# A hybrid encoder layer: the order of inputs, roundings and taps around the up-projection

## The chip, the cores and the metric

The kernel runs on one core of a Trainium2 chip. The metric is the device time of one execution in microseconds (us); lower is better. Five engines with instruction queues of their own work side by side: PE (TensorE, the matmuls; PEld is its weight load), DVE (VectorE), ACT (ScalarE), POOL (GpSimd) and SP (SyncE, which here only issues DMAs). Each engine works through its list in order, and semaphores tie the lists together.

## The reference

One inference step of one layer, over 2048 prompt tokens and 64 sample tokens (2112 columns), model width 1024, feed-forward width 2816. All in float32.

```
xn = rmsnorm(x, g_attn_pre)
A  = latent attention(xn)          # block-causal
B  = sliding-window attention(xn)
x  = x + rmsnorm(concat(A, B) @ w_out, g_attn_post)
u  = rmsnorm(x, g_ffn_pre) @ w_up                  # 1024 -> 2 x 2816
c  = conv_b + sum over k of ext[:, k:k+t] * conv_w[k]   # causal, width 3
gate, val = split(c)
x  = x + rmsnorm((gelu(gate) * val) @ w_down, g_ffn_post)
```

## The kernel before

The kernel has three stages, each a function: input projection, attention, and `mix_and_ffn` (L1846), which the change touches and which holds the output projection, the up-projection and the down-projection. Float32 matmuls are made from rounded parts: an operand is split by ACT (a rounding copy, "high") and DVE (the rest, "low"), and three products high x high, high x low, low x high are summed.

**Output projection.** Five blocks of 424 tokens (the last has 416), eight tiles `out_chunk(b, j)` each, 24 matmuls a tile (L2471). Its weights come in eight tiles of 512 KB through two raw buffers: `load_out(c)` (SP, L2147) waits until tile c - 2 is split, ACT rounds it (L2580), DVE makes the low part (L2880). `load_a(b)` brings the attention output of a block, which ACT rounds at L2623. `load_x(b)` (L2143) brings the residual x of a block, which DVE reads when it adds the normed output (L2896). ACT empties each PSUM tile (L2588 square, L2596 copy). Normed activations go to DRAM by `keep_xn` (SP, L2159), which waits for DVE's normalisation.

**Up-projection.** 44 "quads" in two token groups: quads 0 to 21 take the first 1056 token columns, quads 22 to 43 the other 1056. One quad makes a gate tile and a value tile of 128 features by seven products i = 0 to 6 in place of eight (a Strassen-like scheme); each product is 24 pairs of matmuls of 264 columns (L2533) on one of the token operands B11, T2, T3, T1, T4, B21, B22, in that order. B11, B21, B22 are loaded; T1 to T4 are sums that DVE makes (L2955 to L2966) of raw tokens, loaded by `load_left` (L2165, L2167) and `load_right` (L2173). ACT rounds them (`x_round`, L2672), DVE makes low parts (L2973). Weights get the same treatment (`up_weights`: ACT L2639, L2641; DVE sums and low parts). Within a quad DVE mixes the PSUM results: `mix_first` (L3021, after product 1), `mix_second`, `mix_lower_right`, `mix_lower_left` (L3054, after product 4), `mix_upper_right` (L3062, after product 6). Then ACT makes the first convolution tap (`tap(q, g)`, L2734 to L2743; g = 1 the value half, which waits for `mix_lower_left`), DVE the other two (L3069, L3072), ACT the gelu, DVE the product with the gate, and SP stores it.

PE waits for these at fixed products; of those, `mix_first` is wanted ahead of product 4, and the mix of the quad before ahead of products 0 to 2.

**Late norms.** The residuals and norms of output blocks 3 and 4 are not done in the output projection but inside quads: in quads 1 to 4 and 6 to 9 DVE adds two residual tiles a quad (`late_residual`), ACT squares them (`late_square`, L2762), POOL sums the squares. In quads 0, 6 and 12 PE sums over partitions after product 4 and ACT takes the root (`late_invert`, L2611), and product 0 of the next quad waits for it, because both use one PSUM bank:

```
if i == 0 and q - 1 in LATE_NORM:
    pe.wait_ge(rms_made, LATE_NO + LATE_NORM.index(q - 1) + 1)
```

**The turn.** Between quads 21 and 22 all seven token operands are replaced. SP loads them piece by piece as products of quad 21 set buffers free; DVE goes through sums and low parts in a written order (`change_of_groups`). The rounded weights of quads 22 and 23 (`BACK`) were made once for the first group, kept in DRAM, and are fetched back with `fetch_weights` (L2201 to L2204) in two parts: part 0 for products 0 to 2, part 1 (2048 KB) for products 3 to 6 of the quad.

**Down-projection.** Five blocks, eight tiles each (L2554); the low parts of the first block's rows are `h_low` (DVE, L3103).

Of the kernel before, what the change touches and what calls it, by code (L numbers as in the profile page):

```python
# [52 lines left out]
KF = D_FF // P  # L53
# [1792 lines left out]
def mix_and_ffn(nc, d, mix, attend, old_sems):  # L1846
# [5 lines left out]
    with ExitStack() as ctx:  # L1852
# [276 lines left out]
        def _(sp):  # L2129
# [9 lines left out]
            def load_x(b):  # L2139
                col, n = cols(b)  # L2140
                if b >= 2:
                    sp.wait_ge(xn_out[b % 2], 32 * (b // 2))
                sp.dma_start(xo[b % 2][:, :, 0:n], d["x"][:, :, col:col + n]).then_inc(x_in[b % 2], 16)  # L2143

            def load_out(c):
                sp.wait_ge(w_split, c - 1)
                sp.dma_start(w_raw[:, c % 2, 0:KD], d["w_out"][c]).then_inc(w_in[c % 2], 16)  # L2147
# [69 lines left out]
            load_a(1)  # L2217
            sp.dma_start(eps_col[:], d["eps"]).then_inc(const_in, 16)
            sp.dma_start(gains[:], d["gains"]).then_inc(const_in, 16)
            load_x(0)  # L2220
            for c in range(6, KD):
                load_out(c)
            sp.dma_start(conv_w[:], d["conv_w"]).then_inc(const_in, 16)
            sp.dma_start(conv_b[:], d["conv_b"]).then_inc(const_in, 16)
            sp.dma_start(halo_s[:], d["conv_state"]).then_inc(const_in, 16)
# [14 lines left out]
                    sp.dma_start(d["yo_scr"][b - LAST + 1][:, of, 0:n], yo[b % 2][:, of, 0:n]).then_inc(yo_out, 16)  # L2240

            sp.wait_ge(chunk_done, KD * LAST)
            load_left(0, B11, 0, 0)
            keep_xn(LAST - 2, 1)
            sp.wait_ge(xn_out[0], 64)
            load_right(0, T3, 1, 0)
            load_right(0, T2, 2, 1)
# [57 lines left out]
            for q in range(QUADS):  # L2305
                nxt, turn, last = q + 2 < QUADS, q == KF - 1, q == QUADS - 1
                if last:
                    sp.wait_ge(h_out, stores_of_h(KF))
                    load_down(0)
                for t in late_x1(q):  # L2310
                    late_first(t)
                for t in late_xn(q):
                    late_second(t)
                sp.wait_ge(chunk_done, product(q, 0))
                if nxt:
                    load_weights(q + 2, A11)
                if turn:
                    for p in range(2):
                        sp.wait_ge(late_out[p], 16 * 2 * KD)
                    load_left(1, B11, 0, 0)  # L2320
                if last:
                    load_h(0, 0)
                if turn or last:
                    sp.wait_ge(chunk_done, product(q, 1))
                if turn:
                    load_right(1, T2, 2, 1)
                if last:
                    load_h(0, 1)
                sp.wait_ge(chunk_done, product(q, 2))
                if nxt:  # L2330
                    load_weights(q + 2, A21)
                if turn:
                    load_right(1, T3, 1, 0)
                if q + 2 == BACK[0]:
                    fetch_weights(q + 2, 0)
                if last:
                    for g in range(2, 5):
                        load_h(0, g)
                    load_down(1)
                if 1 <= q < KF:  # L2340
                    keep_h(q - 1)
                sp.wait_ge(chunk_done, product(q, 3))
                if last:
                    load_h(0, 5)
                sp.wait_ge(chunk_done, product(q, 4))
                if nxt:
                    load_weights(q + 2, A22)
                if turn:
                    load_left(1, T4, 3, 1)
                if q > KF + 2:  # L2350
                    keep_h(q - 1)
                sp.wait_ge(chunk_done, product(q, 5))
                if nxt:
                    load_weights(q + 2, A12)
                if turn:
                    load_left(1, B21, 5, 1)
                if q + 1 in (KEPT, KEPT + 1):
                    keep_weights(q + 1)
                for t in late_x1(q):
                    late_first_out(t)  # L2360
                for t in late_xn(q):
                    late_second_out(t)
                sp.wait_ge(chunk_done, product(q, 6))
                if turn:
                    load_right(1, B22, 4, 1)
                if q + 2 == BACK[0]:
                    fetch_weights(q + 2, 1)
                if q + 2 == BACK[1]:
                    fetch_weights(q + 2, 0)
                    fetch_weights(q + 2, 1)  # L2370
                if KF <= q <= KF + 2:
                    keep_h(q - 1)
# [202 lines left out]
        def _(act):  # L2575
# [98 lines left out]
            for b in range(BLOCKS):  # L2674
                for j in range(KD):
                    if b == 0 and j < KD - 2:
                        if j == 0:
                            act.wait_ge(chunk_done, 1)
                        out_weights(j + 2)
                    out_tile(b, j)  # L2680
                    if b and j == 0:
                        invert(2 * b - 2, cols(b - 1)[1])
                    if 0 < b < LAST and j == 6:
                        invert(2 * b - 1, cols(b - 1)[1])
                    for t in (2 * j - 2, 2 * j - 1) if 0 < b < LAST and 1 <= j <= 4 else ():
                        res_square(b - 1, t)
                    for k in splits_at(j) if b < LAST else ():
                        att(b + 1, k)
                    if b == LAST and j == 2:
                        x_round(0, B11)  # L2690
                    if b == LAST and j == 3:
                        up_weights(0, 0)
                        up_weights(0, 1)
                    if b == LAST and j == 4:
                        x_round(0, T2)
                    if b == LAST and j == 5:
                        x_round(0, T3)
                    if b == LAST and j == 6:
                        x_round(0, T1)
                        x_round(0, T4)  # L2700
# [75 lines left out]
            for q in range(QUADS):  # L2776
# [24 lines left out]
                    gelu(q - 1)  # L2801
                if q == 0:
                    x_round(0, B22)
                if q in LATE_NORM:
                    late_invert(LATE_NORM.index(q))
                for t in late_x1(q):
                    late_square(t)
                if q == KF - 1:
                    x_round(1, B11)
                if q < KF:  # L2810
                    tap(q, 1)

            def down_weights(c):
                half = c % 2
# [60 lines left out]
        def _(dve):  # L2875
# [183 lines left out]
            def mix_upper_right(q):  # L3059
                dve.wait_ge(chunk_done, product(q, 6))  # L3060
                dve.wait_ge(mixed, 5 * q + 4)
                dve.tensor_tensor(right(0, q), pair[slots_of(q)[3]], right(0, q), ALU.add).then_inc(mixed, 1)  # L3062
# [124 lines left out]
                next_quad(q)  # L3187
            for k in range(3):
                h_low(0, k)
            mix_upper_right(QUADS - 1)  # L3190
            for k in range(3, HALF):
                h_low(0, k)
            down_weights(1)
            for k in range(HALF, KF):
                h_low(0, k)

            def final(b, j):
                n = cols(b)[1]
# [234 lines left out]
```

## Time and profile before

| what | value |
|---|---|
| median of 3 runs | 2635.36 us (2635.35, 2635.36, 2637.81) |
| the profiled execution | 2632.94 us, span 2631.1 us |
| granted TensorE clock, mean | 0.986 |
| PE busy | 2544.0 us (97%) |
| PEld busy | 2347.8 us (89%) |
| DVE busy | 1924.6 us (73%) |
| ACT busy | 1289.3 us (49%) |
| POOL busy | 474.5 us (18%) |
| DMA | 382.12 MB, mean 145 GB/s |

The span runs from the first to the last instruction of one profiled execution. Busy time is time in which an engine executes; the clock is the share of full TensorE speed that was granted. In rows of the timeline a bracket such as [3.52 <-DVE mf_rounded L2880] says how long the engine had stood idle before the row, and which instruction or transfer ended that idle time.

### The profile page before, as it was taken

How to read it: one execution, taken by the hardware profiler on the slowest of the kernel's cores; microseconds unless marked ns; L12 is line 12 of the kernel's file. 1: busy time of each engine (PE TensorE's matmuls, PEld its weight loads, DVE VectorE, ACT ScalarE, POOL GpSimd, SP SyncE). 2: the span in 40 equal slices, each digit the busy share in tenths (PEclk: the TensorE clock that was granted, in tenths of full speed). 3: DMA queues.
4: the chain of work that ended last, by engine and by line, in shares of the span. 5: the costliest groups of instructions: out<-in, count | busy, mean ns of one | idle time of the engine just before them, and what ended most of it. 6: DMA issues, size and time to landing. Idle time of an engine off the chain costs nothing. (4 is left out here: it accounts for less than half of the span.)

```text
span 2631.1 us, 42786 instructions
## 1 busy us (share of the span) xinstructions
PE 2544.0 (97%) x15721; PEld 2347.8 (89%) x15721; DVE 1924.6 (73%) x2629; ACT 1289.3 (49%) x2477; POOL 474.5 (18%) x367
## 2 busy tenths in 40 slices
PE   8999978899999999999999999999999999999997
PEld 7999955577777779999999999899999999999997
DVE  6877668787877864978888887988887755455454
ACT  5444258576767773454444443544444534334242
POOL 1111041243444434440010000000000011111111
PEclk9999989899999999999999999999999999999999
DMA  7666556544444424556443335322222454654633
GB/s 217 229 223 226 197 181 173 106 86 82 83 83 78 82 90 156 172 187 235 159 133 104 115 111 199 137 86 78 74 77 87 148 196 139 244 175 171 237 132 120
DMA packets 225556, 382.12 MB, mean 145 GB/s; under 512 B 57285, under 2 KB 162469, under 8 KB 223525
## 3 DMA queue, kind: packets, MB, share of 16 engines
q1 hardware_dynamic: 225348, 379.44, 46.6%
q8 instruction: 120, 1.97, 0.3%
q14 instruction: 88, 0.71, 0.1%
HBM read 272.84 MB, written 107.30 MB: 144 GB/s over the span
## 5 line engine op out<-in xcount | busy, mean ns | idle before, releaser
L2533 PE MATMUL mf_ps<-mf_rounded,mix_rest_rounded 128*128 128x264 f32 x4752 | 675.3, 285 | 0.8 <-DVE mf_area L3021 0.8
L2533 PEld LDWEIGHTS mf_ps<-mf_rounded,mix_rest_rounded 128*128 128x128 f32 x4752 | 618.8, 189 | 2.1 <-DVE mf_area L3021 1.0
L2554 PE MATMUL mf_ps<-mf_rounded,mix_rest_rounded 128*128 128x424 f32 (+1 forms) x2616 | 505.2, 354 | 0.7 <-DVE mf_rounded L3103 0.7
L2554 PEld LDWEIGHTS mf_ps<-mf_rounded,mix_rest_rounded 128*128 128x128 f32 x2616 | 491.0, 188 | 12.9 <-issue 1.3
L3098 DVE TENSOR_TENSOR mix_rest_rounded<-mf_area,mix_rest_rounded 128x1408 fp32r<-128x1408 f32 x80 | 129.8, 1623 | 245.4 <-ACT mix_rest_rounded L2820 245.4
L2533 PE MATMUL mf_ps<-mf_rounded,mf_rounded 128*128 128x264 f32 x1584 | 280.7, 286 | 11.2 <-DVE room_rounded L2973 6.4
L2820 ACT ACTIVATE mix_rest_rounded<-mf_area 128x1408 fp32r<-128x1408 f32 x80 | 110.5, 1381 | 306.9 <-PE mf_ps L2554 306.9
L1643 PE MATMUL at_ps<-ahead_q,ahead_k 96*128 96x512 f32 (+8 forms) x1008 | 258.7, 365 | 0.3 <-DMA ahead_q<-la_turned_top 0.3
L1700 ACT ACTIVATE la_prob<-at_ps 128x512 f32<-128x512 f32 (+1 forms) x336 | 175.5, 522 | 153.1 <-PE at_ps L1643 141.3
L2433 POOL TENSOR_TENSOR mf_area<-mf_area 128x424 f32<-128x424 f32 (+1 forms) x97 | 160.4, 1654 | 493.3 <-ACT mf_area L2588 374.7
L2533 PEld LDWEIGHTS mf_ps<-mf_rounded,mf_rounded 128*128 128x128 f32 x1584 | 228.7, 189 | 13.1 <-issue 6.6
L1743 DVE TENSOR_REDUCE la_part<-at_ps 128x1 f32<-128x512 f32 (+4 forms) x328 | 188.7, 594 | 60.2 <-PE at_ps L1629 57.9
L1643 PEld LDWEIGHTS at_ps<-ahead_q,ahead_k 96*128 96x128 f32 (+2 forms) x1008 | 180.3, 192 | 37.4 <-DMA ahead_q<-la_turned_top 0.4
L1441 DVE TENSOR_TENSOR la_low<-la_prob,la_high 128x512 fp32r<-128x512 f32 (+3 forms) x227 | 154.6, 688 | 34.3 <-ACT la_high L1701 30.7
L1701 ACT ACTIVATE la_high<-at_ps 128x512 fp32r<-128x512 f32 (+1 forms) x336 | 174.2, 518 | 0.0
L1441 POOL TENSOR_TENSOR la_low<-la_prob,la_high 128x512 fp32r<-128x512 f32 (+3 forms) x109 | 123.9, 1137 | 270.1 <-ACT la_high L1701 242.3
L778 PE MATMUL pi_acc<-pi_x_hi,pi_w_hi 128*128 128x424 f32 (+1 forms) x400 | 147.3, 368 | 11.1 <-DVE pi_x_lo L555 8.2
L778 PE MATMUL pi_acc<-pi_x_lo,pi_w_hi 128*128 128x424 f32 (+1 forms) x400 | 143.0, 357 | 0.0
L778 PE MATMUL pi_acc<-pi_x_hi,pi_w_lo 128*128 128x424 f32 (+1 forms) x400 | 142.7, 357 | 0.0
L3069 DVE SCALAR_TENSOR_TENSOR mf_area<-mf_area,mf_conv_w 128x1056 f32<-128x1056 f32 (+1 forms) x88 | 116.5, 1324 | 30.8 <-ACT mf_area L2743 30.7
L2430 POOL COPY mf_area<-room 128x424 f32<-128x424 f32 x1 | 1.5, 1519 | 720.2 <-ACT room L2588 720.2
L1629 PE MATMUL at_ps<-ahead_k,ahead_q 112*128 112x512 f32 (+4 forms) x328 | 120.4, 388 | 10.7 <-DVE la_part L1743 10.4
(249 smaller groups left out, 4610.1 us busy)
## 6 DMA issues: line engine op xcount, KB each, us to landing
mf_area<-in_w_down SPq DMA_DIRECT2D x80, 704.0 KB, 4.1
mix_rest<-in_w_up SPq DMA_DIRECT2D x168, 256.0 KB, 2.8
pi_w_raw<-in_w_in SPq DMA_DIRECT2D x49, 512.0 KB, 6.4
h_scr<-mf_area SPq DMA_DIRECT2D x22, 528.0 KB, 3.6
h_scr<-mf_area SPq DMA_DIRECT2D x22, 496.0 KB, 3.4
mf_area<-h_scr SPq DMA_DIRECT2D x8, 1060.0 KB, 6.8
la_rec_all<-inv_scr SPq DMA_DIRECT2D x32, 256.0 KB
ahead_k<-kn_scr SPq DMA_DIRECT2D x28, 280.0 KB, 5.0
```

What stands on the lines that cost most here:

```text
L778: mm = pe.matmul(acc[:, g, 0:n], w[:, s, k], x[:, par, k, 0:n], start=(k == 0 and m == 0), stop=(k == KD - 1 and m == 2))
L1441: eng.tensor_tensor(low[0:keys, x % RING, off:n], prob[0:keys, x % RAWS, off:n], high[0:keys, x % RING, off:n].bitcast(F32), ALU.subtract) ...
L1629: pe.matmul(sx[0:rows, (NCH * p + first_chunk[pos] + m) % 2, 0:n], q[0:MR, p, 0, q0:q0 + rows], k[0:MR, p, 0, c0:c0 + n], start=True, stop ...
L1643: mm = pe.matmul(out, k[0:rows, p, a, c0:c0 + keys], q[0:rows, p, b, n0 + off:n0 + n], start=(term == 0), stop=(term == 2))
L1700: act.activation(prob[0:keys, x % RAWS, off:n], sc[0:keys, x % 4, off:n], ACT.Exp, scale=MLA_SCALE)
L1701: act.activation(high[0:keys, x % RING, off:n], sc[0:keys, x % 4, off:n], ACT.Exp, scale=MLA_SCALE).then_inc(exp_done, 1)
L1743: dve.tensor_reduce(part[0:rows, parity(p, pos), t, slot:slot + 1], sx[0:rows, bank, 0:n], AX_X, ALU.max).then_inc(sx_free, 1)
L2433: pool.tensor_tensor(ss[kind][:, 0:n], tile[:, 0:n], ss[kind][:, 0:n], ALU.add).then_inc(sq_added, 1)
L2533: mm = pe.matmul(pair[slots[i]][:, e], w[:, k], x[:, e * HB:(e + 1) * HB], start=(k == 0 and m == 0 and i < 5), stop=(k == KH - 1 and m == 2),
L2554: mm = pe.matmul(acc[:, t % 2, 0:n], w[:, half, k], x(b, kk)[:, 0:n], start=(kk == 0 and e == 0), stop=(kk == KF - 1 and e == 2))
L3069: dve.scalar_tensor_tensor(out=cv[g][:, 0:n], in0=u[g][:, 1:1 + n], scalar=conv_w[:, 1, tile:tile + 1], in1=cv[g][:, 0:n], op0=ALU.mult, o ...
L3098: dve.tensor_tensor(w_lo[:, half], wd_raw[half], w_hi[:, half].bitcast(F32), ALU.subtract).then_inc(w_split, 1)
```

## The change

Six edits, all in `mix_and_ffn`:

1. SP: `load_x(0)` moves behind `load_out(6)` and `load_out(7)`.
2. SP: the second half of `keep_xn` of block 2 moves ahead of the first load of B11 tokens.
3. SP: part 1 of the kept weights of quad 22 is fetched in quad 21 after the T4 tokens (behind product 4), and no longer in quad 20 behind product 6.
4. ACT: `up_weights(0, 0)` and `(0, 1)` come behind the evacuation of output tile (4, 4) instead of (4, 3).
5. ACT, every quad of the first group: `tap(q, 1)` (and in quad 21 the rounding of the new B11) comes ahead of `late_invert` and the late squares.
6. DVE: the last `mix_upper_right` comes behind all `h_low` of the first block.

```
-            load_x(0)
             for c in range(6, KD):
                 load_out(c)
+            load_x(0)
...
+            keep_xn(LAST - 2, 1)
             load_left(0, B11, 0, 0)
-            keep_xn(LAST - 2, 1)
             sp.wait_ge(xn_out[0], 64)
             load_right(0, T3, 1, 0)
...
                 if turn:
                     load_left(1, T4, 3, 1)
+                    fetch_weights(BACK[0], 1)
...
                 sp.wait_ge(chunk_done, product(q, 6))
                 if turn:
                     load_right(1, B22, 4, 1)
-                if q + 2 == BACK[0]:
-                    fetch_weights(q + 2, 1)
                 if q + 2 == BACK[1]:
                     fetch_weights(q + 2, 0)
                     fetch_weights(q + 2, 1)
...
-                    if b == LAST and j == 3:
+                    if b == LAST and j == 4:
                         up_weights(0, 0)
                         up_weights(0, 1)
-                    if b == LAST and j == 4:
                         x_round(0, T2)
...
+                if q == KF - 1:
+                    x_round(1, B11)
+                if q < KF:
+                    tap(q, 1)
                 if q in LATE_NORM:
                     late_invert(LATE_NORM.index(q))
                 for t in late_x1(q):
                     late_square(t)
-                if q == KF - 1:
-                    x_round(1, B11)
-                if q < KF:
-                    tap(q, 1)
...
             for k in range(3):
                 h_low(0, k)
-            mix_upper_right(QUADS - 1)
             for k in range(3, HALF):
                 h_low(0, k)
             down_weights(1)
             for k in range(HALF, KF):
                 h_low(0, k)
+            mix_upper_right(QUADS - 1)
```

## Rows read from the trace of the kernel before

**Rows 1.** Waits of PE, output projection to down-projection: total us, times, longest.
```profile
PE mf_ps L2533 <- DVE mf_area L3062: 4.8, 8, 1.5
```

**Rows 2.** Timeline, output block 0: start us, us, engine, line, operation [idle before].
```profile
988.01 18.79 PE L2471 MATMUL mf_ps<-mix_rest_rounded,mf_rounded 128*128 128x424 f32 x96
...
1000.76 1.01 ACT L2623 ACTIVATE mf_rounded<-mf_area 128x424 fp32r<-128x424 f32 x2 [2.21 <-DMA mf_area<-att_scr]
...
1007.95 1.06 ACT L2580 ACTIVATE mf_rounded<-room 128x1024 fp32r<-128x1024 f32 x1 [6.18 <-DMA room<-in_w_out]
...
1010.32 12.25 PE L2471 MATMUL mf_ps<-mix_rest_rounded,mf_rounded 128*128 128x424 f32 x48 [3.52 <-DVE mf_rounded L2880]
...
1032.97 0.66 DVE L2896 SCALAR_TENSOR_TENSOR mf_area<-mf_area,mf_gains 128x424 f32<-128x424 f32 x1
```

**Rows 3.** Timeline, last output block and the prelude of quad 0.
```profile
1143.40 0.36 SPq L2159 DMA_DIRECT2D xn_scr<-mf_area  x1
...
1151.37 0.36 SPq L2173 DMA_DIRECT2D mf_area<-xn_scr  x1
...
1157.00 2.36 DVE L2955 TENSOR_TENSOR mf_area<-mf_area 128x2112 f32<-128x2112 f32 x1 [10.41 <-DMA mf_area<-xn_scr]
...
1164.85 1.49 ACT L2639 ACTIVATE mf_rounded<-mix_rest 128x1536 fp32r<-128x1536 f32 x1 [7.23 <-DVE mix_rest L2931]
...
1169.00 2.42 PE L2471 MATMUL mf_ps<-mix_rest_rounded,mf_rounded 128*128 128x416 f32 x8 [3.23 <-ACT mf_area L2596]
```

**Rows 4.** Timeline, the turn (quads 21 and 22).
```profile
1629.88 0.36 SPq L2173 DMA_DIRECT2D mf_area<-xn_scr  x1
...
1638.56 2.36 DVE L2955 TENSOR_TENSOR mf_area<-mf_area 128x2112 f32<-128x2112 f32 x1 [5.06 <-DMA mf_area<-xn_scr]
...
1651.89 0.56 PE L2533 MATMUL mf_ps<-mf_rounded,mf_rounded 128*128 128x264 f32 x1 [6.43 <-DVE room_rounded L2973]
```

**Rows 5.** Windows after three waits: length; busy PE, PEld, DVE, ACT, POOL; clock, DMA, GB/s.
```profile
1010.32:1016.30 5.98, 5.98 (x17) 5.68 (x18) 5.93 (x7) 3.95 (x8) 3.00 (x2) 0.50 0.00 0
1169.00:1173.30 4.30, 4.30 (x15) 4.15 (x15) 4.30 (x4) 4.30 (x9) 2.60 (x2) 0.60 0.01 4
1651.89:1658.10 6.21, 6.21 (x28) 6.21 (x29) 6.21 (x11) 6.21 (x12) 0.00 (x0) 0.51 0.79 333
```

**Rows 6.** Windows of quads: 0, 1, 2 to 5, 8 to 10, and 19.
```profile
1179.76:1202.03 22.27, 21.50 (x173) 21.25 (x172) 22.23 (x32) 10.30 (x16) 1.32 (x1) 1.00 0.65 223
1202.03:1223.48 21.45, 20.91 (x170) 20.57 (x169) 17.84 (x19) 9.80 (x12) 0.00 (x0) 1.00 0.39 128
1223.48:1309.89 86.41, 83.58 (x675) 82.17 (x673) 74.02 (x81) 39.02 (x55) 9.78 (x8) 1.00 0.57 207
1351.53:1415.64 64.11, 62.69 (x506) 61.67 (x505) 54.87 (x60) 29.59 (x42) 7.67 (x6) 1.00 0.37 122
1580.01:1600.46 20.45, 20.45 (x170) 20.45 (x169) 17.37 (x18) 8.53 (x11) 0.00 (x0) 1.00 0.37 120
```

**Rows 7.** Timeline of DVE, quads 2 and 3.
```profile
1249.00 1.32 DVE L3069 SCALAR_TENSOR_TENSOR mf_area<-mf_area,mf_conv_w 128x1056 f32<-128x1056 f32 x1 [2.12 <-ACT mf_area L2743]
```

**Rows 8.** DMA issues, turn and prelude: issues, KB each, median us to landing.
```profile
mix_rest_rounded<-up_keep SPq DMA_DIRECT2D x1, 2048.0 KB, 8.6
...
xn_scr<-mf_area SPq DMA_DIRECT2D x2, 848.0 KB, 6.3
```

**Rows 9.** Timeline, quad 0 and the start of quad 1.
```profile
1192.37 3.21 PE L2533 MATMUL mf_ps<-mf_rounded,mix_rest_rounded 128*128 128x264 f32 x24 [0.77 <-DVE mf_area L3021]
...
1197.06 0.59 ACT L2611 ACTIVATE mf_area<-mf_ps,mf_eps 128x416 f32<-128x416 f32 x1
...
1203.96 1.26 ACT L2743 ACTIVATE mf_area<-mf_area,mf_conv_b,mf_conv_w 128x1056 f32<-128x1056 f32 x1
```

**Rows 10.** Timeline, from the last quad into the down-projection.
```profile
2102.05 0.71 DVE L3062 TENSOR_TENSOR mf_area<-mf_ps,mf_area 128x528 f32<-128x528 f32 x1 [3.48 <-PE mf_ps L2533]
...
2109.03 6.62 PE L2554 MATMUL mf_ps<-mf_rounded,mix_rest_rounded 128*128 128x424 f32 x33 [0.66 <-DVE mf_rounded L3103]
```

## Prediction before the change was run

> **What bounds the kernel now.** I read the profile table first: TensorE is busy nearly the whole span, so a saving exists only where TensorE stands idle or runs at its lower clock. The waits of TensorE in the last stage come next. Counted in time, four places lead: the turn between the token groups, many short waits inside the up-projection quads, a late weight tile in the first block of the output projection, and a late evacuation in its last block [rows 1 to 4]. The windows view then gives the cost of each place, because a wait is followed by slow matmuls that the waits view does not count. After waits of 3.52, 3.23 and 6.43 us TensorE ran 5.98, 4.30 and 6.21 us at granted clocks of 0.50, 0.60 and 0.51, about its 1.2 GHz level [rows 2 to 5]. Lost by the clock alone: 5.98 x 0.50 = 3.0, 4.30 x 0.40 = 1.7, 6.21 x 0.49 = 3.0 us. The plain quad is my floor: 20.45 us at clock 1.00, or 2.92 per product [rows 6].
>
> **Inputs of the output projection (SP list, x block behind the last two weight tiles).** TensorE ends tiles 2 to 5 of block 0 at 988.01 + 18.79 = 1006.80 and starts tile 6 at 1010.32, after DVE's low part. ScalarE rounded that tile only at 1007.95, after 6.18 us of waiting for its DMA; the x block stands ahead of it in SP's list [rows 2]. Tiles 6 and 7 are 48 matmuls; at 18.79 / 96 = 0.196 us they would end at 1016.2, but end at 10.32 + 12.25 = 1022.6, so 6.4 us are lost, clock included. After the change: the second attention block lands at 1000.76; in the next 7.19 us the x block (1.7 MB) and the tile (0.5 MB) landed, so the tile alone needs some 1.7 us and lands near 1002.4. Rounding takes 1.06 and DVE was done 1.31 after that (1009.01 to 1010.32), so tile 6 is ready at 1004.8, before 1006.80. The x block then lands near 1010; its first reader runs at 1032.97 [rows 2], 20 us later, which hides the move. Gain 6.4, at least nothing (if the tile stays late), at most 6.4.
>
> **Taps ahead of late squares (ScalarE).** Quads 2 to 5 take 86.41 us instead of 4 x 20.45 = 81.80, and quads 8 to 10 take 64.11 instead of 61.35: 7.4 us over the floor [rows 6]. DVE is busy 74.02 / 4 = 18.5 us a quad there, less than 20.45, but stands 2.12 us at its convolution waiting for a tap of ScalarE [rows 7], which in the code stands behind the late squares, and those wait for DVE's own residuals. 18.5 + 2.1 and the smaller waits beside it exceed 20.45, so TensorE waits for DVE's last mix, 4.8 us in 8 waits [rows 1]. With the tap first, DVE needs about 19 us and the square's work, which nothing reads for several products, fits behind. I take the whole excess, 7.4; bounds are 0 and 7.4, with TensorE's idle time in the two windows (2.83 + 1.42 = 4.3) between them.
>
> **Kept weights behind the tokens (SP list).** At the turn the 2 MB fetch runs 8.6 us [rows 8], and the T3 tokens, issued at 1629.88, release DVE at 1638.56: 8.68 us. The same load in the prelude took 1151.37 to 1157.00, 5.63 us [rows 3, 4]. So DVE's chain of sums and low parts, unbroken from there to TensorE's release, starts 3.05 earlier. TensorE's wait of 6.43 shrinks to some 4, since product (22,0) also begins a little earlier. A wait that long still lowers the clock; I price the fall at the middle of the rows, (1.7 + 3.0) / 2 = 2.35, against 3.0 before. Gain 3.05 + 0.65 = 3.7. Bounds: 0 if the tokens land no sooner, 6.1 if the clock stays up. The fetch is now issued after product (21,4), near 1636 (product (22,0) ends at 1651.89 - 6.43 = 1645.46; three products earlier is 1636.7). At 8.6 us it lands at 1645, at double that at 1653; product (22,3), its first reader, is due at 1648.84 + 2 x 2.92 + 2.35 = 1657.0. The B21 and B22 tokens queued behind it serve products (22,5) and (22,6), 6 and 9 us later.
>
> **First quad: three edits that meet.** (a) keep_xn goes ahead of B11's load. It waits for DVE's norm, so its issue at 1143.40 does not move and B11's is what moves back; but it no longer shares the DMA engines. It needed 1151.37 - 1143.40 = 7.97; the median of the two halves, 6.3, puts the unshared first half at 4.6 [rows 3, 8]. That is 3.4 sooner; I take 3.3, with 0 as the other bound. B11, some 2 us later, is read together with T3 and lands by then. (b) Weight rounding behind evacuation (4,4): TensorE's 3.23 us wait and its slow stretch [rows 3, 5] vanish, because ScalarE no longer sits at L2639 behind DVE (7.23 us of waiting [rows 3]) with an evacuation queued behind it. But DVE is busy 22.23 of 22.27 us of quad 0 [rows 6], so it is what sets the next point: product (0,4) started at 1192.37 after DVE's first mix [rows 9] and moves only with DVE, to 1189.07. So edit (b) alone turns into a wait at (0,4). (c) The first late norm. Product (1,0) waits for late_invert(0), which now stands behind tap(0,1), which waits for DVE's mix_lower_left(0). Before, the inversion ran at 1197.06 and the tap ended at 1203.96 + 1.26 = 1205.22 [rows 9]. Now the tap ends at 1205.22 - 3.3 = 1201.92 and the inversion, 0.59 long, at 1202.5. Without it, (1,0) would start at 1189.07 + (1202.03 - 1192.37) = 1198.7. So a new wait of 3.8 us appears, as long as those that lowered the clock: 2.35 more. Quad 1 ends at 1202.5 + 20.45 + 2.35 = 1225.3, against 1223.48 [rows 6]: a loss of 1.8. Bounds: if the new wait did not hold TensorE at all, 1198.7 + 20.45 = 1219.2, a gain of 4.3; if (a) also gave nothing, a loss of 1.8 + 3.3 = 5.1. At quads 6 and 12 the same order holds, but there DVE is on time, the tap and inversion are some 2 us after the mix of product 4, and two products of 2.92 still lie ahead of the reader: nothing.
>
> The Trainium skill, "TensorE: Matmul & The Clock Gate", section "HAM oscillation — how this bites in real kernels", says that a TensorE that idles on a wait is throttled again and starts its next burst cold, so that each such wait costs more than its own length. The three stretches above agree (0.50, 0.60, 0.51), and by that rule the new wait at (1,0) costs 3.8 and half the slow stretch; read without it, the loss of 1.8 would be a gain of 0.5.
>
> **Last mix of the up-projection behind the low parts (DVE).** DVE stands 3.48 us for TensorE's last product before L3062, and the low parts queued behind it make TensorE wait 0.66 us in the first tile of the down-projection [rows 10]. With the mix behind all low parts this goes: 0.7. The mix then comes some 9 us later; what follows it (tap, gelu, product with the gate) feeds the down-projection's later rows, and costs one for one only beyond that cover. Bounds 0 and 0.7.
>
> **Sum.** -6.4 - 7.4 - 3.7 + 1.8 - 0.7 = -16.4. From the profiled execution's 2632.94 that gives 2616.5; the median of the runs is 2635.36, 2.42 above it, so 2619.0.
>
> **Rivals.**
> 1. The new wait at (1,0) does not lower the clock (-2.35: 2616.7), or does not come at all (-6.1: 2612.9), because DVE catches up further than its inputs. For it: the mixes are short. Against: DVE's full window in quad 0.
> 2. The turn gains nothing, since DMA is crowded there anyway and the tokens still take 8.7 us: 2622.7. For it: three token loads share the engines.
> 3. Quads 2 to 5 and 8 to 10 stay DVE-bound, the squares now delaying the next tap: the reorder does nothing, 2626.4.
> 4. The weight tile stays late, because SP issues it only when ScalarE and DVE free its buffer: 2625.4.
> 5. Slower: the kept weights, now issued at 1636 behind the tokens, land too late for product (22,3). Each us beyond 1657.0 costs one, for TensorE has no other work. From 11 us late it eats up what the rest gives (2630.1), from 21.6 us late (2640.6) the kernel is slower, at about 2641; that needs 42 us from issue to landing where the row has 8.6.
>
> **How the numbers follow.** Forecast as summed 0.50, own range 2616 to 2622; rival 1 0.22; rival 2 0.10; rival 3 0.05; rival 4 0.05; rival 5 0.08, of which 0.05 ends near no change and 0.03 slower. 2612 to 2624 holds the first three, 0.82. A change under 0.2% (5.3 us) can't be told from none here; all cases but rival 5 are faster by more, so 0.92, 0.05, 0.03.
>
> **What would show it.** In the profile after: no wait of TensorE at tile 6 of block 0, and clock 1.00 from there; no wait at (4,6); a wait near 2.4 us at product (0,4) and one near 3.8 us at (1,0), the second released by ScalarE's L2611 square root, with a half-clock stretch behind it; quads 2 to 5 and 8 to 10 near 20.45; a wait near 4 us at (22,1); no wait on low parts after the last quad. I am wrong if quads 2 to 5 keep their waits, or if (22,3) or (0,4) waits longer than said.

## The result, and the profile after

The changed kernel takes 2622.56 us (median of five runs, 2621.72 to 2623.10); the kernel before, run beside it, 2635.35. The ratio is 0.9957, 95% interval 0.9945 to 0.9968: 11.3 us faster (8.4 to 14.5); the two medians differ by 12.8. The profiled executions say the same, 2632.94 against 2621.72, 11.2 us. The forecast was 16.4 us. The direction was right, and the forecast gain too large: the median of 2622.56, and 2635.35 x 0.9957 = 2624.0 as well, lie above the forecast's own range of 2616 to 2622; the wider range, 2612 to 2624, ends there.

Below, "before" and "after" name the two kernels, product (q, i) is product i of quad q, and tile (b, j) is tile j of output block b. The profile accounts for those 11.2 us place by place. Windows of the kernel after (length; busy PE, PEld, DVE, ACT, POOL with counts; clock; DMA share; GB/s): from output tile (4,2) to quad 0; quad 0; quad 1; quads 2 to 5; quads 6 and 7; quads 8 to 10; quads 21 and 22; and the slow stretches behind product (0,4) and product (22,1).

```profile
1140.44:1167.77 27.33, 27.33 (x145) 26.92 (x145) 19.16 (x14) 16.77 (x30) 9.94 (x5) 1.00 0.81 298
1167.77:1196.95 29.18, 23.43 (x173) 22.83 (x173) 27.45 (x36) 13.69 (x23) 4.05 (x3) 0.94 0.54 183
1196.95:1219.02 22.07, 22.07 (x169) 22.07 (x169) 20.03 (x22) 11.18 (x15) 2.28 (x2) 0.92 0.33 112
1219.02:1302.35 83.33, 82.56 (x675) 81.98 (x674) 74.26 (x76) 35.72 (x49) 10.68 (x7) 1.00 0.60 213
1302.35:1344.65 42.30, 41.86 (x343) 41.68 (x342) 39.27 (x42) 22.51 (x31) 3.97 (x3) 1.00 0.39 132
1344.65:1406.01 61.36, 61.36 (x507) 61.36 (x506) 58.44 (x58) 27.40 (x38) 8.12 (x6) 1.00 0.36 124
1611.29:1662.02 50.73, 44.12 (x339) 43.76 (x337) 41.22 (x55) 22.34 (x41) 0.00 (x0) 0.90 0.75 274
1183.48:1188.03 4.55, 4.55 (x25) 4.55 (x26) 4.55 (x7) 4.55 (x6) 0.00 (x0) 0.62 0.00 0
1641.66:1647.80 6.14, 6.14 (x28) 6.14 (x29) 6.14 (x11) 6.14 (x12) 0.00 (x0) 0.50 1.05 436
```

Two windows of the kernel before that were not shown, tile (4,2) to quad 0, and quads 21 and 22:

```profile
1147.39:1179.76 32.37, 29.14 (x146) 28.36 (x146) 22.25 (x16) 18.45 (x33) 11.56 (x6) 0.95 0.71 256
1620.92:1672.24 51.32, 44.13 (x338) 43.77 (x337) 41.21 (x55) 22.34 (x41) 0.00 (x0) 0.90 0.73 271
```

Read against [rows 2, 6, 10], in us; the first line is from PE's timeline (978.73 to 1147.39 and 978.25 to 1140.44), and so is the last (2101.85 to 2115.57 and 2091.61 to 2104.32); quads 6 and 7 of the kernel before lie between two windows of [rows 6], 1309.89 to 1351.53:

| place | before | after | change | forecast |
|---|---|---|---|---|
| output projection up to tile (4,2) | 168.66 | 162.19 | -6.5 | -6.4 |
| tile (4,2) to the end of quad 1 | 76.09 | 78.58 | +2.5 | +1.8 |
| quads 2 to 5 | 86.41 | 83.33 | -3.1 | -4.6 |
| quads 6 and 7 | 41.64 | 42.30 | +0.7 | 0 |
| quads 8 to 10 | 64.11 | 61.36 | -2.75 | -2.8 |
| quads 21 and 22 (the turn) | 51.32 | 50.73 | -0.6 | -3.7 |
| first tile of the down-projection | 13.72 | 12.71 | -1.0 | -0.7 |

That is -10.75; the output projection also began 0.5 us earlier in this execution, which no edit explains. The largest miss is the turn.

The waits of PE from the output projection to the down-projection, kernel after (total us, times, longest):

```profile
PE mf_ps L2532 <- DVE room_rounded L2971: 7.0, 2, 6.4
PE mf_ps L2532 <- DVE mf_area L3019: 3.2, 2, 3.0
PE mf_ps L2532 <- ACT mf_area L2610: 2.7, 2, 2.2
PE mf_ps L2532 <- DVE mf_area L3060: 0.6, 1, 0.6
PE mf_ps L2532 <- DVE mf_rounded L2971: 0.2, 1, 0.2
```

The 4.8 us in 8 waits on the last mix of [rows 1] have shrunk to 0.6 in one. New are 3.0 on the first mix (L3019, product (0,4)) and 2.2 on the root (L2610, product (1,0)); the turn's wait stands where it stood, 6.4.

**Tile 6 of block 0.** ScalarE now rounds the tile at 1003.21 instead of 1007.95 [rows 2], and PE runs 144 matmuls of tiles 2 to 7 through. Timeline, kernel after:

```profile
987.53 28.06 PE L2470 MATMUL mf_ps<-mix_rest_rounded,mf_rounded 128*128 128x424 f32 x144
...
1003.21 1.06 ACT L2579 ACTIVATE mf_rounded<-room 128x1024 fp32r<-128x1024 f32 x1 [1.89 <-DMA room<-in_w_out]
```

**The turn.** Timeline of SP, DVE and PE, kernel after. The first row is the load of T2, the second that of T3, the third DVE's first sum.

```profile
1617.32 0.36 SPq L2173 DMA_DIRECT2D room<-xn_scr  x1
1620.24 0.36 SPq L2173 DMA_DIRECT2D mf_area<-xn_scr  x1
...
1628.32 2.36 DVE L2953 TENSOR_TENSOR mf_area<-mf_area 128x2112 f32<-128x2112 f32 x1 [4.45 <-DMA mf_area<-xn_scr]
...
1641.66 0.78 PE L2532 MATMUL mf_ps<-mf_rounded,mf_rounded 128*128 128x264 f32 x2 [6.45 <-DVE room_rounded L2971]
```

From issue to release T3 now takes 8.08 us, with no fetch in front of it; before it took 8.68 [rows 4]. The 5.63 us that the forecast carried over from the prelude [rows 3] did not come. The same kernel, profiled a second time (after_again):

```profile
1619.30 0.36 SPq L2173 DMA_DIRECT2D mf_area<-xn_scr  x1
...
1625.99 2.36 DVE L2953 TENSOR_TENSOR mf_area<-mf_area 128x2112 f32<-128x2112 f32 x1 [3.06 <-DMA mf_area<-xn_scr]
```

Here T3 took 6.69 us, and the wait at (22,1) was 5.45. In the six profiles with the fetch moved and T2 issued ahead of T3 it took 6.7 to 8.35, in the four with the fetch in front 8.7 to 9.3. Why one and the same order takes 6.7 or 8.1 us is not shown.

**First quad.** Timeline of SP, DVE, PE and ACT, kernel after:

```profile
1136.53 0.36 SPq L2159 DMA_DIRECT2D xn_scr<-mf_area  x1
...
1141.16 0.36 SPq L2173 DMA_DIRECT2D mf_area<-xn_scr  x1
...
1148.42 2.36 DVE L2953 TENSOR_TENSOR mf_area<-mf_area 128x2112 f32<-128x2112 f32 x1 [8.77 <-DMA mf_area<-xn_scr]
...
1183.48 4.71 PE L2532 MATMUL mf_ps<-mf_rounded,mix_rest_rounded 128*128 128x264 f32 x24 [3.02 <-DVE mf_area L3019]
...
1196.22 0.59 ACT L2610 ACTIVATE mf_area<-mf_ps,mf_eps 128x416 f32<-128x416 f32 x1
...
1196.95 0.52 PE L2532 MATMUL mf_ps<-room_rounded,mf_rounded 128*128 128x264 f32 x2 [2.22 <-ACT mf_area L2610]
```

T3 was issued 3.26 us sooner, counted from tile (4,2) (1151.37 - 1147.39 = 3.98 before, 1141.16 - 1140.44 = 0.72 after), as forecast; but it released DVE only 1.63 sooner (9.61 against 7.98), because the load itself now took 7.26 us instead of 5.63: the B11 load, now issued behind the store at 1136.93, landed only at 1144.22, so the two ran side by side for 3.1 us. In the kernels that issue B11 first (before, e3, e5, e6) T3 took 5.6 to 5.7 us here, in those that issue it behind the store 6.9 to 7.3; e13, which moves T3 itself, is left out.

**Quad 4.** It takes 21.7 us, the others beside it 20.45 to 20.7. Timeline of SP and ACT, kernel after: the late loads of quad 3, the store of the gated product, and the tap of quad 3.

```profile
1249.98 0.32 SPq L2273 DMA_DIRECT2D mf_area<-yo_scr  x1
...
1252.72 0.42 SPq L2300 DMA_DIRECT2D h_scr<-mf_area  x1
...
1260.79 0.20 ACT L2732 ACTIVATE mf_area<-mf_halo 128x2 f32<-128x2 f32 x1 [6.91 <-DMA h_scr<-mf_area]
```

The tap waits not for ScalarE's queue but for a store to land: the tap overwrites the buffer that the store of quad 2's result is read from.

### The profile page after: what moved, and what is told of

Read it like the earlier page. It is cut to its first block, busy times and chain, and to the rows that moved or that the text cites. A ratio compares the mean times of both kernels' runs of the same rounds, so it can differ in the third digit from the quotient of the medians.

```text
span 2619.8 us, 42787 instructions
## 1 busy us (share of the span) xinstructions
PE 2540.2 (97%) x15721; PEld 2345.2 (90%) x15721; DVE 1933.9 (74%) x2629; ACT 1289.3 (49%) x2477; POOL 481.8 (18%) x367
## 4 chain that ended last, share of the span: by engine, by line
PE 47%; DVE 2%; issue 1%; ACT 1%; POOL 1%; DMA 0%; DVEq 0%; ACTq 0%
PE mf_ps L2532 29%; PE mf_ps L2553 18%; POOL mf_area L2432 1%; ACT mf_rounded L2833 0%; DMA mf_area<-xn_scr 0%; DVE mf_area L3067 0%; ACT mix_rest_rounded L2818 0%; DVE mf_area L2889 0%; DVE mix_rest L3228 0%; PE mf_ps L2480 0%; DVE mix_rest L3236 0%; DVE mf_area L3052 0%; DVE mf_area L3070 0%; DVE mf_rounded L2971 0%; DVE mf_area L2964 0%
## 5 line engine op out<-in xcount | busy, mean ns | idle before, releaser
L2432 POOL TENSOR_TENSOR mf_area<-mf_area 128x424 f32<-128x424 f32 (+1 forms) x97 | 167.3, 1725 | 475.1 <-ACT mf_area L2587 363.7
L1441 DVE TENSOR_TENSOR la_low<-la_prob,la_high 128x512 fp32r<-128x512 f32 (+3 forms) x227 | 154.2, 686 | 34.3 <-ACT la_high L1701 30.6
```

The costliest lines, as they stand in the source:

```text
L1441: eng.tensor_tensor(low[0:keys, x % RING, off:n], prob[0:keys, x % RAWS, off:n], high[0:keys, x % RING, off:n].bitcast(F32), ALU.subtract) ...
L2432: pool.tensor_tensor(ss[kind][:, 0:n], tile[:, 0:n], ss[kind][:, 0:n], ALU.add).then_inc(sq_added, 1)
```

## The experiments

Times are medians; each ratio is against runs of the kernel before on the same chip.

| kernel | us | ratio to before, interval |
|---|---|---|
| after, run again | 2621.85 | 0.9956 (0.9942 to 0.9969) |
| e1_fetch_back | 2622.35 | 0.9962 (0.9949 to 0.9974) |
| e2_root_first | 2616.97 | 0.9939 (0.9922 to 0.9956) |
| e3_keep_back | 2623.96 | 0.9962 (0.9948 to 0.9976) |
| e4_weights_back | 2623.00 | 0.9957 (0.9940 to 0.9974) |
| e5_x_alone | 2627.59 | 0.9977 (0.9967 to 0.9986) |
| e6_taps_alone | 2633.96 | 0.9996 (0.9987 to 1.0006) |
| e10_sp_order | 2617.93 | 0.9943 (0.9926 to 0.9960) |
| e11_t3_first | 2617.57 | 0.9942 (0.9925 to 0.9958) |
| e12_three | 2615.93 | 0.9930 (0.9916 to 0.9943) |
| e13_early_t3 | 2615.69 | 0.9932 (0.9918 to 0.9946) |
| e14_mix_first | 2615.43 | 0.9930 (0.9916 to 0.9943) |

The medians tell differences of some 4 us; smaller ones are read from the windows, which don't carry what the earlier stages add. The windows vary too: from tile (4,2) to quad 2, where their code is the same, after, after_again, e1 and e11 took 78.6, 78.3, 78.3 and 76.9 us.

**e1_fetch_back: the fetch in quad 20 again.**

```
                     load_left(1, T4, 3, 1)
-                    fetch_weights(BACK[0], 1)
...
+                if q + 2 == BACK[0]:
+                    fetch_weights(q + 2, 1)
```

> The changed kernel with the fetch of the kept weights put back to quad 20 (edit 3 undone). Theory Q (the tokens queue behind one another, not behind the fetch: T3 was released 8.1 us after its issue with the fetch out of the way and 8.7 with it): undoing it costs about 0.6 us, the wait at product (22,1) stays near 6.4. Rival, the forecast's own price: it costs 3.7 us and the wait grows by 3.

Measured: quads 21 and 22 take 51.16 us, 0.4 more than after, and the wait at (22,1) is the same:

```profile
PE mf_ps L2533 <- DVE room_rounded L2972: 6.4, 1, 6.4
PE mf_ps L2533 <- DVE mf_rounded L2972: 1.2, 1, 1.2
```

Theory Q holds against the forecast's price. The equal wait hides a small gain: with the fetch in front, product (22,0) itself waits 0.8 to 1.4 us for B11's low part, so the start of (22,1) says more than the length of the wait. It comes 31.0 to 31.6 us after the start of quad 21 with the fetch in front and 29.0 to 30.6 with it moved. One profile is too few for the size, since the turn varies: the four kernels with the early fetch (before, e1, e5, e6) took 51.2 to 51.6 us for the two quads, the six with the fetch moved and T2 first (after twice, e2, e3, e4, e10) 48.8 to 50.75, on average 1.4 less. Edit 3 is worth some 1.4 us, not 3.7.

**e11_t3_first: T3 ahead of T2 at the turn.**

```
-                if turn:
-                    load_right(1, T2, 2, 1)
...
                     load_right(1, T3, 1, 0)
+                    load_right(1, T2, 2, 1)
```

> The changed kernel with the T3 tokens of the turn issued ahead of the T2 tokens (T2 waits for T3's buffer). Theory Q (T3 was late because T2 and B11 stood ahead of it in the DMA engines): T3 is released within 6 us of its issue in place of 8.1, DVE's chain starts 2 to 3 us sooner and the wait at product (22,1) falls from 6.45 to 4 or less, 2 to 4 us faster. Rival (one such load takes 8 us there whatever stands ahead, because the store of the gated product runs beside it): the wait stays at 6.4.

Measured, SP, DVE and PE of this kernel:

```profile
1617.73 0.36 SPq L2173 DMA_DIRECT2D mf_area<-xn_scr  x1
1618.14 0.50 SPq L2173 DMA_DIRECT2D room<-xn_scr  x1
...
1623.61 2.36 DVE L2952 TENSOR_TENSOR mf_area<-mf_area 128x2112 f32<-128x2112 f32 x1 [2.30 <-DMA mf_area<-xn_scr]
...
1636.94 0.74 PE L2531 MATMUL mf_ps<-mf_rounded,mf_rounded 128*128 128x264 f32 x2 [4.68 <-DVE room_rounded L2970]
```

T3, now first in line, is there 5.88 us after its issue, and the wait falls to 4.68, a little over the 4 expected. Quads 21 and 22 take 47.34 us, 3.4 less than after and 2.7 less than the average of the six, part of it a shorter slow stretch. So it was the T2 tokens ahead of it that held T3; B11 had just landed. The rival, that a load takes 8 us there whatever stands ahead, falls. The Trainium skill, "DMA: Bandwidth & Descriptors", section "Queues, rings and completion order", says that all DMAs of SP go through one row of rings and that each DMA engine consumes its ring in order. The runs agree: T3 took 6.7 to 8.35 us behind T2 and 5.7 to 5.9 ahead of it (e11 to e14).

**e2_root_first: the root ahead of the tap again, the squares still behind it.**

```
+                if q in LATE_NORM:
+                    late_invert(LATE_NORM.index(q))
                 if q == KF - 1:
                     x_round(1, B11)
                 if q < KF:
                     tap(q, 1)
-                if q in LATE_NORM:
-                    late_invert(LATE_NORM.index(q))
```

> The changed kernel with the root of the late norms put back ahead of the tap; the late squares stay behind it. Theory R (the wait of 2.2 us at product (1,0) is the root's place alone): that wait and the half-clock stretch behind it (quad 1 takes 22.07 instead of 20.45) go, 3.8 us faster, quads 0 and 1 together near 47.4 instead of 51.25. Rival, DVE sets the start of quad 1 too: under 1 us faster, and a wait on DVE's mix takes its place.

Measured: windows of quads 0, 1, and 6 and 7 of this kernel.

```profile
1165.93:1192.26 26.33, 22.95 (x174) 22.53 (x174) 26.26 (x35) 11.88 (x19) 3.83 (x3) 0.94 0.55 189
1192.26:1212.74 20.48, 20.48 (x170) 20.48 (x169) 16.87 (x18) 10.27 (x15) 0.00 (x0) 1.00 0.41 138
...
1297.07:1338.71 41.64, 41.64 (x342) 41.64 (x341) 38.61 (x42) 21.75 (x29) 2.58 (x3) 1.00 0.39 132
```

Quads 0 and 1 take 46.81 us instead of 51.25, quads 6 and 7 41.64 instead of 42.30. Theory R holds; with the root behind the tap, quad 6 pays too. By its median the kernel is 5 to 6 us faster than e1 and e4 on the same chip (2616.97 against 2622.35 and 2623.00). The slow clock of quad 1 goes with the wait.

**e6_taps_alone: edit 5 alone on the kernel before.** The diff is the tap hunk of the change.

> The kernel before with edit 5 alone (tap ahead of the root and of the late squares). Theory: the squares' part is worth about 5 us (quads 2 to 10), the root's part costs about 4 at product (1,0) with the slow clock behind it, so the sum is about 1 us faster, with a wait of some 3.8 us at (1,0) released by the root. Rival, the forecast's price for the taps without the root's: 7.4 us faster.

Measured: no change that the medians show, 0.9996 (0.9987 to 1.0006, which has room for the 1 us expected). PE waits of quads 0 to 12 in this kernel:

```profile
PE mf_ps L2533 <- ACT mf_area L2611: 4.1, 2, 3.6
PE mf_ps L2533 <- DVE mf_area L3021: 1.0, 2, 0.8
PE mf_ps L2533 <- DVE mf_area L3062: 0.7, 1, 0.7
```

The 3.6 us wait on the root at (1,0) is the one the forecast had worked out as 3.8. In windows: quads 0 and 1 cost 48.93 instead of 43.72 (+5.2), quads 2 to 10 save 5.0 net. One edit of two halves, one worth 5.6 us (quads 2 to 5 and 8 to 10) and one costing 5.8 (quads 0, 1, 6 and 7), adds up to nothing.

**e10_sp_order: SP's list around the kept weights, on e2_root_first.**

```
-                if nxt:
+                if nxt and q not in (KEPT, KEPT + 1):
                     load_weights(q + 2, A11)
...
                     keep_h(q - 1)
+                if q in (KEPT, KEPT + 1):
+                    load_weights(q + 2, A11)
...
-                if q + 1 in (KEPT, KEPT + 1):
-                    keep_weights(q + 1)
                 for t in late_x1(q):
                     late_first_out(t)
+                if q + 1 in (KEPT, KEPT + 1):
+                    keep_weights(q + 1)
```

> As e2_root_first, and in SP's list the late stores of quads 1 and 2 ahead of the keeping of weights, and in quads 2 and 3 the store of the gated product ahead of the load that waits for the kept weights. Theory H (what is left of quad 4's excess is a store of the gated product held up in SP's list and then behind 3.5 MB of kept weights, so that the next tap starts late): quad 4 falls from 22.2 us in e2_root_first to 21 or less, about 1.3 us faster than that kernel. Rival (DVE slowed by POOL's sums of squares): quad 4 keeps over 21.5.

Measured: the tap of quad 3 in e2_root_first, and then the same row and the window of quads 2 to 5 in e10_sp_order.

```profile
1255.51 0.20 ACT L2732 ACTIVATE mf_area<-mf_halo 128x2 f32<-128x2 f32 x1 [6.89 <-DMA h_scr<-mf_area]
```

```profile
1253.59 0.20 ACT L2734 ACTIVATE mf_area<-mf_halo 128x2 f32<-128x2 f32 x1 [4.17 <-DVE mf_area L3054]
```

```profile
1214.75:1296.56 81.81, 81.81 (x674) 81.81 (x673) 77.94 (x78) 37.30 (x53) 11.82 (x8) 1.00 0.61 222
```

The tap now waits only for the mix, and quads 2 to 5 run at the floor, 81.81 instead of 84.33 in e2_root_first. Theory H holds as a mechanism. POOL's sums are as many in both windows (8) and can't be the cause. In the other runs of the changed order, the later the store landed, the longer was quad 4, if not strictly: tap held 0.8 us, quad 4 20.5 (e11); 1.3 and 20.75 (e3); 1.7 and 21.1 (after_again); 2.7 and 22.2 (e2); 2.75 and 21.7 (after); 3.4 and 22.8 (e4). By the median this kernel is not faster than e2_root_first (2617.93 against 2616.97), so the 1.3 us expected are not shown in the time; its quad 0 took 1.35 us longer in the profile. That is the clock: the first 8.10 us behind the same wait at (0,4), 3.03 us in e2_root_first (first row) and 3.04 here (second row):

```profile
1181.40:1189.50 8.10, 8.09 (x54) 8.09 (x55) 8.10 (x12) 5.41 (x7) 0.00 (x0) 0.82 0.10 34
1181.90:1190.00 8.10, 8.06 (x41) 8.05 (x42) 8.10 (x12) 5.43 (x7) 0.00 (x0) 0.62 0.10 35
```

Lost by the clock: 8.10 x 0.18 = 1.5 and 8.10 x 0.38 = 3.1 us. Why the slow stretch lasted longer behind an equal wait is not shown.

**e3_keep_back and e4_weights_back: edits 2 and 4 undone, one at a time.**

```
-            keep_xn(LAST - 2, 1)
             load_left(0, B11, 0, 0)
+            keep_xn(LAST - 2, 1)
```

> The changed kernel with the B11 tokens loaded ahead of the second half of keep_xn again (edit 2 undone). Theory Q (the bytes ahead of T3 in the DMA engines stay the same, only their order changes): DVE's first sum starts 1.6 us later and quad 1 ends about 1.6 later. Rival, the forecast's price: 3.3 us later. Rival 2: no difference.

Measured: from tile (4,2) to quad 2 80.62 us, 2.0 more than after; DVE's first sum starts 10.22 after tile (4,2) instead of 7.98. Nearer to theory Q's 1.6 than to the forecast's 3.3. Over all profiles this sum starts 9.5 to 10.2 us after tile (4,2) with B11 first and 7.6 to 8.0 with the store first (e13 aside). DVE's first sum in this kernel:

```profile
1153.84 2.99 DVE L2953 TENSOR_TENSOR mf_area<-mf_area 128x2112 f32<-128x2112 f32 x1 [11.01 <-DMA mf_area<-xn_scr]
```

It also has a wait of 1.79 us for ScalarE at tile (4,7), and slow matmuls in the window behind it:

```profile
1168.40:1172.50 4.10, 4.10 (x14) 3.93 (x15) 4.10 (x3) 4.10 (x9) 4.10 (x1) 0.58 0.66 240
```

```
-                    if b == LAST and j == 4:
+                    if b == LAST and j == 3:
                         up_weights(0, 0)
                         up_weights(0, 1)
+                    if b == LAST and j == 4:
                         x_round(0, T2)
```

> The changed kernel with the rounding of quad 0's weights ahead of the evacuation of output tile (4,4) again (edit 4 undone). Theory V (DVE sets product (0,4), so whatever TensorE gains ahead of it is given back there): a wait near 3 us returns at output tile (4,6), the one at product (0,4) shrinks by as much, the end moves by less than 1 us. Rival: the edit is worth its own stall, 3.2 us and the slow clock behind it, 5 us slower.

Measured: from tile (4,2) to quad 2 78.44 us, 0.1 less than after. PE's waits in that stretch:

```profile
PE mf_ps L2532 <- DVE mf_area L3020: 2.5, 1, 2.5
PE mf_ps L2532 <- ACT mf_area L2610: 2.2, 1, 2.2
PE mf_ps L2470 <- ACT mf_area L2595: 1.0, 1, 1.0
```

Theory V holds: in this order edit 4 is worth nothing; with the root ahead of the tap, as in e2, it was not undone. The wait that returns at (4,6) is 1.0, not 3, since with edit 2 the weights come sooner; the 0.5 us within product (0,1) goes and (0,4) shrinks from 3.0 to 2.5.

**e5_x_alone: edit 1 alone on the kernel before.** The diff is the first hunk of the change.

> The kernel before with edit 1 alone (x block behind the last two weight tiles). Forecast: 6.4 us faster, no wait at tile 6 of block 0, the last output block starts 6.4 sooner, and nothing of it is given back later, since all later work shifts with it. Rival: part is given back in the first quad, whose DVE work is paced by transfers; under 4 us faster.

Measured: 6.2 us faster. The 3.3 us wait at (4,6) and all later ones stand as before; nothing is given back.

**e12_three, e13_early_t3, e14_mix_first, and the changed kernel again.** e12_three puts e2, e10 and e11 together. e13 adds an earlier T3 in the prelude, e14 the first mix of quad 0 ahead of three sums of weights:

```
+            sp.wait_ge(xn_out[0], 48)
             keep_xn(LAST - 2, 1)
             load_left(0, B11, 0, 0)
-            sp.wait_ge(xn_out[0], 64)
             load_right(0, T3, 1, 0)
+            sp.wait_ge(xn_out[0], 64)
             load_right(0, T2, 2, 1)
```

```
+                if q == 0:
+                    mix_first(q)
                 if more:
                     sums(q + 1, 0)
...
-                mix_first(q)
+                if q:
+                    mix_first(q)
```

> The changed kernel with three repairs together: the root ahead of the tap, T3 ahead of T2 at the turn, and the order of SP's list around the kept weights as in e10_sp_order. Theory (the three places are apart and DVE and DMA have room in between): the gains add, 4 to 5 for the root, 3.4 for the turn, up to 1.3 for quad 4: 8 to 9 us faster than the changed kernel, near 2614. Rival (what is gained early is given back at the turn, whose loads start at a product's end in any case): 5 us or less.

> As e12_three, and in the prelude the T3 tokens issued as soon as the first half of block 2's normed rows is in DRAM, in place of both halves. Theory Q (the load of T3 is paced by what stands ahead of it, and DVE's whole chain of quad 0 hangs on it): DVE's first sum starts about 2 us sooner, the wait at product (0,4) falls from 3.0 to about 1, the slow clock behind it goes: 2 to 4 us faster than e12_three. Rival (T2 then comes later and DVE waits for it at its second sum): no gain.

> As e12_three, and in quad 0 DVE's first mix ahead of the three sums of quad 1's weights. Theory D (the 3.03 us wait at product (0,4), the same in every run whatever the transfers did, is DVE's own chain from the low part of T2 to the first mix, and three sums of 0.68 us stand in it): the wait falls by 2.0 to about 1.0 and with it the half-clock stretch (1.8 us in e12_three); quad 0 from 26.45 to 22.5 to 24.5 us, 2 to 4 us faster. Rival (the sums come due right behind, and a wait on quad 1's weights or on product (0,5) takes its place): no gain.

> The changed kernel itself, beside the two others on one chip: about 2622, 0.43% under the kernel before; quad 4 may take anything from 20.5 to 22.8 us, as it did in the runs so far, if its excess hangs on when the store of the gated product lands.

Measured: e12_three is 5.9 us faster than the changed kernel run beside it (2615.93 against 2621.85; 0.9930 against 0.9956 of before), under the 8 to 9 expected and over the rival's 5. It beats both kernels. The changed kernel repeats its result; its quad 4 took 21.1 us this time and its turn 48.8. Against that profile the windows of e12 give 4.7 us for the root (tile (4,2) to quad 2 74.3 instead of 78.3, quads 6 and 7 41.6 instead of 42.3), 1.2 for the turn (47.6) and nothing for SP's order (quads 2 to 5 82.9 instead of 82.7). So e10's floor did not come again with the same order of SP: in e12 to e14 quads 2 to 5 took 82.8 to 83.3. In e12 and e13 no wait of PE above 0.1 us is left in them, quad 4 takes 20.7, and products 2 to 4 take 3.0 us each instead of 2.92; the cause is open.

e13 gives nothing by its median, and its stretch from tile (4,2) to quad 2 is 1.6 us longer than that of e12. The reason is not the rival's, for DVE stands 0.2 us at its second sum in both. In this edit the store of the second half also stands behind the new wait, and leaves 1.3 us later than in e12, counted from tile (4,2). SP and DVE of e13:

```profile
1139.21 1.10 SPq L2173 DMA_DIRECT2D mf_area<-xn_scr  x1
...
1150.17 2.36 DVE L2955 TENSOR_TENSOR mf_area<-mf_area 128x2112 f32<-128x2112 f32 x1 [10.10 <-DMA mf_area<-xn_scr]
```

Issued sooner, T3 takes 10.96 us, and DVE starts 9.31 after tile (4,2) against 7.66 in e12_three: the second half of the norm store, B11 and T3 stand in the same queue. From the issue of that store to DVE's start it is 11.9 us in e13 (from 1138.26) and 11.6 in e12 (1139.85 to 1151.42): issuing T3 earlier did not bring the bytes sooner. Theory Q was right in what paces the load and my use of it wrong.

e14 shows what the 3.0 us at (0,4) are. PE's waits in e14:

```profile
1182.76 3.18 PE L2533 MATMUL mf_ps<-mf_rounded,mix_rest_rounded 128*128 128x264 f32 x24 [1.10 <-DVE mf_area L3020]
1191.37 3.16 PE L2533 MATMUL mf_ps<-mf_rounded,mix_rest_rounded 128*128 128x264 f32 x24 [1.51 <-DVE mf_rounded L2972]
```

The wait falls from 3.04 to 1.10, as theory D says, and a new one of 1.51 us comes at product (0,6), with two of 0.5 and 0.4 in quads 1 and 2. Quads 0 to 2 take 25.14 + 21.41 + 21.25 = 67.80 us against 26.45 + 20.48 + 20.81 = 67.74 in e12_three. The rival holds for the sum: in e14 DVE is busy 25.07 of the 25.14 us of quad 0, so moving its work only moves the wait.

## Why the prediction was right or wrong, point by point

- **Inputs of the output projection: right.** -6.5 in the profile and -6.2 alone (e5), forecast -6.4. The late tile, its clock and the cover of the x block were as worked out.
- **Taps ahead of late squares: cause right, size too large.** Forecast 7.4, measured 5.8 for quads 2 to 5 and 8 to 10. Quads 8 to 10 went to the floor as forecast, with the root back in its place too (e2, 61.36 us). In quads 2 to 5 I put the whole excess on ScalarE's queue; part of it, 1.3 us in quad 4, was the tap's own wait for the store of the gated product, which SP issues late around the keeping of weights. That wait showed when the other one was gone; without it (e10) quads 2 to 5 took 81.81, the whole of the forecast, though not again in e12 to e14 (82.8 to 83.3).
- **The turn: the step that failed most.** Forecast -3.7, measured -0.6 in this profile and some -1.4 over all runs. The failing term is the 3.05 us by which T3 was to come sooner, carried over from "the same load in the prelude took ... 5.63 us". It compared a load with little ahead of it with one behind two others: moving the fetch brought T3 from 9.1 to 7.8 us on average, not to 5.63. The fetch was all but done when T3 was issued (issued at 1621.17, 8.6 us long, against 1629.88). Without it in front, B11 landed 2.9 us sooner after its issue, T2 1.5, T3 0.6: the loads are issued 2.9 us apart, at the ends of products, and each takes longer than that, so T2 holds T3 with or without the fetch. e1 and e11 show it. Rival 2 ("three token loads share the engines") had this mechanism, at a chance of 0.10; that its 2622.7 is the measured 2622.56 is luck, since other terms missed as well.
- **First quad: shape right, +2.5 for +1.8, and the near number partly luck.** The move of keep_xn brought DVE's first sum 1.6 to 2.2 us forward instead of 3.3, by the same mistake: T3 left 3.26 us sooner and landed 1.63 sooner. Product (0,4) came 1.9 sooner, counted from tile (4,2). Edit 4 was worth nothing, as argued (e4). Priced at nothing was the slow stretch behind (0,4), though the forecast had a wait of 2.4 us there: 3.02 us of waiting, then 4.55 us at clock 0.62, 4.55 x 0.38 = 1.7 us. The wait on the root came, 2.2 us instead of 3.8, because that slow stretch brought TensorE later to (1,0); e6, with 0.8 us of waiting at (0,4), had 3.6, and e11, with clock 0.63 over 8.10 us behind (0,4), had 1.07. So the forecast was too hopeful by 1.4 (DVE) and 1.7 (the stretch behind (0,4)), too gloomy by 1.6 (the wait) and 0.7 (the stretch behind it, below), and the four misses nearly cancel. "At quads 6 and 12 ... nothing" failed in quad 6: 0.44 us of waiting at (7,0), 0.6 in all (e2).
- **Last mix: right.** -1.0 for -0.7; no wait on the low parts is left.
- **The slow stretch behind the new wait at (1,0): came as forecast, size too large.** Forecast 2.35 from rows with longer waits; quad 1 ran at 0.92 and took 1.6 us over the floor.

The forecast gain was too large by 5 us: 3.1 at the turn, 2.2 in quads 2 to 7, 0.7 in the first quad, less 0.4 in the two places that gave more than forecast and the 0.5 of the earlier start. Of the forecast's own signs of being wrong, one came: (0,4) waited 3.02 us for some 2.4. Quads 2 to 5 kept 0.8 us of waiting out of 2.8, and (22,3) did not wait.

## What to carry to other kernels

Price a load by the place in the queue that it will have, not by the shortest row of the same shape: list what was issued ahead of it and has not landed, and ask whether an edit takes bytes away from in front of it or only changes their order. When a wait is removed, look for the next wait of the same instruction, in other semaphores as well as in its queue, and price the slow stretch behind each wait that is left. When one edit moves two things, price them apart; here one half paid for the other.

## What the runs showed of the hardware that I had not expected

- A wait of 1.79 us was followed by a slow stretch (e3, tile (4,7): clock 0.58 over the next 4.10 us), as were 2.22 us (quad 1 after: clock 0.92, 1.6 us lost), 3.02 and more. Waits of 1.10 and 1.51 us (e14, clock 1.00 in quads 0 and 1), 1.07 us (e11, quad 1 20.57 us) and 1.62 us (e4, product (4,2): clock 1.00 over the next 4.20 us) were not.
- The cost behind a wait is not fixed by its length: 1.5 us in e2 and 3.1 in e10, both behind some 3.03 us at (0,4).
- The same 1 MB load took 5.6, 5.9, 7.3, 8.1, 8.7 and 11.0 us from issue to release, with different loads and stores ahead of it. With the same ones ahead it still took 6.7 to 8.35 at the turn.
- DVE's first sum of tokens took 2.36 us in most runs, 2.99 in e3 and 3.28 in e5; windows of the first quads differ by up to 1.7 us between runs of the same code.
